# New orders of work in a trunk layer: recurrence, attention, FFN and final norm

## The edit

- Recurrence: the factor `1/sqrt(mean + eps)` was Ln and Exp on ScalarE; it is now Sqrt on ScalarE, placed after the Square of the gates beside the other Sqrt, and a reciprocal on VectorE (`dve_rs`). The copies of the short convolution for chunks 2 and 3 of each tile go from VectorE to ScalarE. On VectorE the work on memory tokens and the scaling of `w_in` rows come ahead of the next tile's evictions.
- Attention: the normalisation of the probabilities goes from GpSimd to VectorE (`dve_pn`); the squares of tiles 3 and 4 go from ScalarE to GpSimd (`pool_sq`); the output product of the last tile is set between the first score products; the norm products of tiles 6 and 7 are put into the next tile's work; `w_q` is loaded in two column halves with a semaphore each.
- FFN: the first up product of a step comes before the first down products of the step before, on TensorE, and the first hidden product before the residual sums on VectorE.
- Last steps: in steps 27 to 29 the down products and residual sums are made in one block; the final norm's products of tiles 0 to 2 and half of tile 3 go to GpSimd (`pool_fin`), each as two instructions; each final norm has a factor buffer of its own (`rsf`); the last norm sum waits for each squared chunk by itself.

Declarations of semaphores are left out of the diff.

```diff
@@ -119,6 +119,7 @@
         rsn = XTB[1].bitcast(F32)[:, 1640:2050]
+        rsf = [XTB[1].bitcast(F32)[:, 410 * i:410 * i + 410] for i in range(5)]
@@ -278,7 +279,10 @@
             W, g = TW[t], 4 * t + j
-            h.wait_ge(s_lxb, g + 1)
+            if j < 2:
+                h.wait_ge(s_lxb, 2 * t + j + 1)
+            else:
+                h.wait_ge(s_lxa, 2 * t + j - 1)
             if j == 0:
@@ -407,10 +411,8 @@
                 h.wait_ge(s_hT, 4 * (n - 2 - OWN0 + 1))
-            h.activation(out=rsb[n % 2][:, 0:W], in_=SSB(n)[:, 0:W], func=AF.Ln, scale=1.0 / D,
+            h.activation(out=rsb[n % 2][:, 0:W], in_=SSB(n)[:, 0:W], func=AF.Sqrt, scale=1.0 / D,
                          bias=epsc[:, 0:1]).then_inc(s_ln_x, 1)
-            h.wait_ge(s_ln_x, n + 1)
-            h.activation(out=rsb[n % 2][:, 0:W], in_=rsb[n % 2][:, 0:W], func=AF.Exp, scale=-0.5).then_inc(s_rsb, 1)
@@ -435,6 +437,11 @@
                                  bias=SM(S_HCLA, j)).then_inc(s_a, 1)
+                    if j < 2:
+                        h.wait_ge(s_c, g + 3)
+                        h.wait_ge(s_i, g + 1)
+                        h.activation(out=lxb[g % 2][:, 0:W], in_=PS[3 + (g + 2) % 3][:, 0:W],
+                                     func=AF.Copy).then_inc(s_lxa, 1)
                     if own(t):
@@ -456,18 +463,12 @@
                                      func=AF.Copy).then_inc(s_kvA, 1)
-                for n in RS_AT(t):
-                    act_rs(h, n)
-                if t == 3:
-                    h.wait_ge(s_ssm, 1)
-                    h.activation(out=rsm[:, :], in_=RB("ssm", 0)[:, 0:256], func=AF.Ln, scale=1.0 / D,
-                                 bias=epsc[:, 0:1]).then_inc(s_lnm, 1)
-                    h.wait_ge(s_lnm, 1)
-                    h.activation(out=rsm[:, :], in_=rsm[:, :], func=AF.Exp, scale=-0.5).then_inc(s_rsm, 1)
                 h.wait_ge(s_a, 4 * t + 4)
...
                 h.activation(out=omb[:, :, 0:W], in_=ab[p][:, :, 0:W], func=AF.Square).then_inc(s_a2, 1)
+                for n in RS_AT(t):
+                    act_rs(h, n)
                 h.wait_ge(s_a2, t + 1)
@@ -475,6 +476,12 @@
                              bias=SM(S_HM2, mi)).then_inc(s_sq, 1)
+                if t == 3:
+                    h.wait_ge(s_ssm, 1)
+                    h.activation(out=rsm[:, :], in_=RB("ssm", 0)[:, 0:256], func=AF.Ln, scale=1.0 / D,
+                                 bias=epsc[:, 0:1]).then_inc(s_lnm, 1)
+                    h.wait_ge(s_lnm, 1)
+                    h.activation(out=rsm[:, :], in_=rsm[:, :], func=AF.Exp, scale=-0.5).then_inc(s_rsm, 1)
                 if own(t):
@@ -534,6 +541,11 @@
+        def dve_rs(h, n):
+            W = TW[n]
+            h.wait_ge(s_ln_x, n + 1)
+            h.reciprocal(out=rsb[n % 2][:, 0:W], in_=rsb[n % 2][:, 0:W]).then_inc(s_rsb, 1)
+
         def dve_zx(h, t, j):
@@ -587,11 +600,9 @@
                     dve_st(h, t, 0)
-                    dve_lx(h, t, 2)
                     dve_scan(h, t - 1, 0)
...
                     dve_st(h, t, 1)
-                    dve_lx(h, t, 3)
                     dve_scan(h, t - 1, 1)
@@ -614,6 +625,8 @@
                     dve_gc(h, n, 2)
+                    for r in RS_AT(t):
+                        dve_rs(h, r)
                     if n + 1 < NT:
@@ -641,33 +652,12 @@
                             dve_xsq(h, 4, i)
+                    for r in RS_AT(t):
+                        dve_rs(h, r)
                     dve_zx(h, n, 0)
...
                 dve_scan(h, t - 1, 3)
-                nx = t + 2 if t < 2 else t + 3
-                dve_zx(h, n, 2)
-                if n < OWN0:
-                    dve_xsq(h, nx, 0)
-                dve_lx(h, n, 0)
-                if n < OWN0:
-                    dve_xsq(h, nx, 1)
-                dve_zx(h, n, 3)
-                if n < OWN0:
-                    dve_xsq(h, nx, 2)
-                    dve_xsq(h, nx, 3)
-                dve_lx(h, n, 1)
-                if KV(t, 1) is not None:
-                    dve_kv(h, KV(t, 1))
-                if n + 1 == OWN0:
-                    dve_hT(h, OWN0)
-                if n == OWN0:
-                    for j in range(3):
-                        dve_gc(h, n, j)
-                    dve_hT(h, n + 1)
-                    dve_gc(h, n, 3)
-                    for i in range(4):
-                        dve_xsq(h, nx, i)
                 if t == 2:
@@ -681,6 +671,32 @@
                                         op0=ALU.mult).then_inc(s_wgD, 1)
+                nx = t + 2 if t < 2 else t + 3
+                dve_zx(h, n, 2)
+                if n < OWN0:
+                    dve_xsq(h, nx, 0)
+                dve_lx(h, n, 0)
+                if n < OWN0:
+                    dve_xsq(h, nx, 1)
+                dve_zx(h, n, 3)
+                if n < OWN0:
+                    dve_xsq(h, nx, 2)
+                    dve_xsq(h, nx, 3)
+                dve_lx(h, n, 1)
+                if t > 2:
+                    for r in RS_AT(t):
+                        dve_rs(h, r)
+                if KV(t, 1) is not None:
+                    dve_kv(h, KV(t, 1))
+                if n + 1 == OWN0:
+                    dve_hT(h, OWN0)
+                if n == OWN0:
+                    for j in range(3):
+                        dve_gc(h, n, j)
+                    dve_hT(h, n + 1)
+                    dve_gc(h, n, 3)
+                    for i in range(4):
+                        dve_xsq(h, nx, i)
             for j in range(4):
@@ -749,6 +765,8 @@
+        RSN = lambda n: rsn if n < 10 else rsf[n - 10]
+
         def act_sq(h, n, ms=range(8)):
@@ -764,17 +782,30 @@
+        SQN = lambda n: 8 * n + 8 if n < 3 else 8 * n - 8
+
+        def pool_sq(h, n):
+            for m in range(8):
+                h.wait_ge(s_xadd, 8 * n + m + 1)
+                if m == 0:
+                    h.wait_ge(s_q, 8 * (n - 1))
+                h.tensor_tensor(out=nrm_dst(n, m), in0=nrm_src(n, m), in1=nrm_src(n, m), op=ALU.mult).then_inc(s_sqnP, 1)
+
         def pe_ssn(h, n, bank):
-            h.wait_ge(s_sqn, 8 * n + 8)
+            if n in (3, 4):
+                h.wait_ge(s_sqnP, 8 * (n - 2))
+            else:
+                h.wait_ge(s_sqn, SQN(n))
             mm(h, PS[bank][:, 0:TU], [(ones1[:], nrm_dst(n, m)) for m in range(8)]).then_inc(s_ssn, 1)
...
         def act_rsn(h, n, bank):
+            r = RSN(n)
             h.wait_ge(s_ssn, n + 1)
-            if n > 0:
+            if 0 < n < 10:
                 h.wait_ge(s_hn, 8 * n)
-            h.activation(out=rsn, in_=PS[bank][:, 0:TU], func=AF.Ln, scale=1.0 / D, bias=epsc[:, 0:1]).then_inc(s_lnn, 1)
+            h.activation(out=r, in_=PS[bank][:, 0:TU], func=AF.Ln, scale=1.0 / D, bias=epsc[:, 0:1]).then_inc(s_lnn, 1)
             h.wait_ge(s_lnn, n + 1)
-            h.activation(out=rsn, in_=rsn, func=AF.Exp, scale=-0.5).then_inc(s_rsn, 1)
+            h.activation(out=r, in_=r, func=AF.Exp, scale=-0.5).then_inc(s_rsn, 1)
@@ -782,7 +813,7 @@
                 out = nrm_src(n, m) if n >= 10 else nrm_dst(n, m)
-                h.scalar_tensor_tensor(out=out, in0=nrm_src(n, m), scalar=P(g, m), in1=rsn, op0=ALU.mult,
+                h.scalar_tensor_tensor(out=out, in0=nrm_src(n, m), scalar=P(g, m), in1=RSN(n), op0=ALU.mult,
                                        op1=ALU.mult).then_inc(s_hn, 1)
@@ -830,14 +861,14 @@
-        def pe_outp(h, u):
+        def pe_outp(h, u, ms=range(8)):
             if u == 0:
...
             h.wait_ge(s_mixC, 4 * u + 4)
-            for m in range(8):
+            for m in ms:
                 o = 8 * u + m
@@ -879,8 +910,8 @@
-        def dve_xadd(h, u):
-            for m in range(8):
+        def dve_xadd(h, u, ms=range(8)):
+            for m in ms:
                 if m == 0:
@@ -926,6 +957,8 @@
                         h.wait_ge(d_wq, 32)
+                    if m == 4:
+                        h.wait_ge(d_wqb, 32)
                     if m < 4:
@@ -993,9 +1026,10 @@
             pe_S(h, 0, (0, 1))
-            pe_q(h, 1, range(4))
+            pe_outp(h, 4, range(4))
             pe_S(h, 0, (2, 3))
-            pe_q(h, 1, range(4, 8))
+            pe_outp(h, 4, range(4, 8))
+            pe_q(h, 1, range(8))
             for u in range(5):
@@ -1059,17 +1093,15 @@
             act_exp(h, 0, 1)
-            evac_q(h, 1, (1, 3))
+            act_sq(h, 2, range(4))
             act_exp(h, 0, 2)
             act_exp(h, 0, 3)
-            evac_q(h, 1, (5, 7))
-            act_sq(h, 2)
+            act_sq(h, 2, range(4, 8))
+            evac_q(h, 1, (1, 3, 5, 7))
             for u in range(5):
...
                 act_rsn(h, (2, 4, 6, 7, 8)[u], 7)
-                if u == 0:
-                    act_sq(h, 3)
                 if u < 4:
@@ -1077,8 +1109,6 @@
                     evac_q(h, u + 2, (1, 3, 5, 7))
-                if u == 0:
-                    act_sq(h, 4)
                 act_sq(h, 5 + u)
@@ -1109,49 +1139,60 @@
             evac_q(h, 0, (0, 2, 4, 6))
```

(120 more changed lines are left out.)

## What the kernel has to compute

```python
def rms_norm(x, g):
    return x * lax.rsqrt(jnp.mean(x * x, axis=-1, keepdims=True) + EPS) * g

h = rms_norm(x, mix_norm_g)
lru_x, lru_gate, conf_a, conf_b = jnp.split(h @ w_in, [512, 1024, 1536], axis=-1)
lru_x = causal_dwconv(lru_x, lru_conv_w, lru_conv_b)        # 4 taps
r = sigmoid(lru_x @ blockdiag(w_a) + b_a); i = sigmoid(lru_x @ blockdiag(w_x) + b_x)
a = exp(-8 * r * softplus(-lam)); u = sqrt(1 - a * a) * i * lru_x
y_lru = scan(h_t = a_t * h_(t-1) + u_t) * gelu(lru_gate)
c = causal_dwconv(conf_a * sigmoid(conf_b), conf_conv_w, conf_conv_b)   # 31 taps
c = silu(layer_norm(c, g, b))
x = x + concat([y_lru, c]) @ w_out

h = rms_norm(x, xa_norm_g); m = rms_norm(mem, mem_norm_g)   # mem: 256 tokens
x = x + softmax((h @ w_q) @ k.T / 16) @ v @ w_o             # 4 heads of 256; k, v = m @ w_kv

g, u = split(rms_norm(x, ffn_norm_g) @ w_up)                # 3072 channels each
g = causal_dwconv(g, ffn_conv_w, ffn_conv_b)                # 3 taps
x = x + (gelu(g) * u) @ w_down
return rms_norm(x, final_norm_g)
```

## The kernel as it stood

| what | number |
|---|---|
| time, median of 3 (lowest to highest) | 1447.51 us (1446.41 to 1451.77) |
| the profiled execution's own time, its span | 1445.49 us, 1444.0 us |
| spans of the eight cores | 1429.4 to 1444.0 us |
| TensorE matmul busy | 1257.8 us, 87% |
| VectorE, ScalarE, GpSimd busy | 874.0, 658.8, 267.8 us (61%, 46%, 19%) |

### Profiler output for the unedited kernel

One profiled execution on the slowest core, in us unless ns is written; L12 is line 12 of the kernel. 1 busy time (PEld: TensorE's weight loads), 2 busy tenths in 40 slices (PEclk: granted clock), 3 DMA queues, 4 the chain that ended last, 5 costly groups with the idle time before them and its releaser, 6 DMA issues.

```text
span 1444.0 us, 21720 instructions; the slowest of 8 cores (1429.4 to 1444.0 us)
## 1 busy us (share of the span) xinstructions
PE 1257.8 (87%) x6760; PEld 653.2 (45%) x6760; DVE 874.0 (61%) x1496; ACT 658.8 (46%) x1103; POOL 267.8 (19%) x343
## 2 busy tenths in 40 slices
PE   3778798879999989989889978999999999999875
PEld 1223343334444545545555544555555555555432
DVE  4686887776665423433557556666666666666566
ACT  1768796746557524423555543222222222223453
POOL 3223343321146200002424530010010100100000
PEclk9999899989999999999999999999999999999988
DMA  9737472301100570051000541032050310500024
GB/s 122 108 59 117 70 113 45 38 11 25 25 1 1 93 199 1 1 98 20 1 1 1 88 67 22 1 49 41 1 88 1 58 31 1 88 1 1 18 77 140
DMA packets 54446, 69.45 MB, mean 48 GB/s; under 512 B 1856, under 2 KB 44992, under 8 KB 54336
## 3 DMA queue, kind: packets, MB, share of 16 engines
q0 software_dynamic: 43552, 51.12, 23.6%
q1 hardware_dynamic: 10784, 16.95, 4.0%
HBM read 110.80 MB, written 8.39 MB: 83 GB/s over the span
## 4 chain that ended last, share of the span: by engine, by line
PE 68%; DVE 11%; issue 8%; ACT 6%; DMA 5%; POOL 1%; DVEq 1%; ACTq 0%; POOLq 0%
PE ps L180 65%; DMA WS<-w_out 2%; DVE mx L1088 2%; DMA WS<-w_in 1%; DVE RX L785 1%; PE ps L286 1%; ACT KVR L1260 1%; DVE WS L1295 1%; DMA WS<-w_q 1%; DVE RX L506 1%; DVE RX L491 1%; PE ps L290 1%; DVE XTB L535 1%; ACT WS L449 1%; DVE TMP L549 1%
## 5 line engine op out<-in xcount | busy, mean ns | idle before, releaser
L180 PE MATMUL ps<-WS,XTB 128*128 128x410 bf16 x1270 | 247.8, 342 | 51.0 <-DVE WS L1295 32.1
L180 PE MATMUL ps<-WS 128*128 128x410 bf16 (+1 forms) x1398 | 258.2, 340 | 9.3 <-DMA WS<-w_q 4.8
L1255 ACT ACTIVATE KVR<-ps,pvs 128x410 f32<-128x410 f32 x120 | 83.0, 692 | 312.5 <-PE ps L180 312.5
L180 PE MATMUL ps<-XTB,WS 128*128 128x416 bf16 (+2 forms) x1024 | 220.7, 369 | 1.6 <-DVE WS L1437 1.6
L180 PEld LDWEIGHTS ps<-WS,XTB 128*128 128x128 bf16 x1270 | 122.6, 98 | 160.5 <-issue 70.2
L180 PEld LDWEIGHTS ps<-WS 128*128 128x128 bf16 x1398 | 136.8, 98 | 120.8 <-issue 16.4
L180 PE MATMUL ps<-MIXR,WS 128*128 128x410 bf16 (+2 forms) x992 | 186.4, 334 | 5.4 <-DMA WS<-w_out 5.4
L180 PE MATMUL ps<-TMP,WS 128*128 128x410 bf16 (+1 forms) x864 | 167.5, 340 | 4.0 <-DVE RX L1107 4.0
L180 PEld LDWEIGHTS ps<-XTB,WS 128*128 128x128 bf16 x1024 | 101.4, 102 | 108.6 <-issue 28.3
L1295 DVE TENSOR_TENSOR WS<-KVR,ps 128x410 bf16<-128x410 f32 x120 | 68.9, 574 | 112.9 <-ACT KVR L1260 110.0
L180 PEld LDWEIGHTS ps<-MIXR,WS 128*128 128x128 bf16 x992 | 96.3, 97 | 80.9 <-issue 8.2
(11 more groups left out here) (153 smaller groups left out, 1409.8 us busy)
## 6 DMA issues: line engine op xcount, KB each, us to landing
WS<-w_up POOLq DMA_DIRECT2D x24, 512.0 KB, 8.5
XTB<-xT POOLq DMA_DIRECT2D x22, 512.0 KB, 9.8
RX<-xT SPq DMA_DIRECT2D x5, 1640.0 KB, 29.3
y<-RX SPq DMA_DIRECT2D x16, 410.0 KB, 3.1
XTB<-w_down POOLq DMA_DIRECT2D x6, 1024.0 KB, 15.9
XTB<-xT POOLq DMA_DIRECT2D x10, 416.0 KB, 7.6
WS<-w_kv POOLq DMA_DIRECT2D x4, 1024.0 KB, 10.6
WS<-w_in POOLq DMA_DIRECT2D x4, 512.0 KB, 13.6
```

The source lines that it names most:

```text
L180: ins = h.matmul(out, l, r, start=(i == 0), stop=(i == len(pairs) - 1))
L1255: h.activation(out=acc[k % 4], in_=PS[k % 3][:, 2:2 + TU], func=AF.Identity, scale=P("fcw", 48 + hc), bias=P("fcb", hc)).then_inc(s_aff, 1)
```

## Timing with the edit

The edit cost 2.2% of the run time.

| | before | changed |
|---|---|---|
| time, median | 1446.96 us | 1480.55 us (1477.16 and up) |
| ratio, 95% interval | | 1.0219 (1.0184 to 1.0255) |
| profiled execution, its span | 1445.49, 1444.0 us | 1477.16, 1475.6 us |

The changed kernel is 2.2% slower (1.0219 times 1446.96 is 1478.7 us), against a forecast of 4.5% faster.

What follows compares the result with a forecast made beforehand. The FFN was taken as the largest part, paced by TensorE. FFN steps -24, last steps -15, tail -7, attention -14 and recurrence -5 us sum to -65 us: about 1382 us, range 1360 to 1412.

Steps and rivals of the forecast that it cites:

- the recurrence's term: Recurrence: ScalarE loses a table load and an activation per tile, VectorE gains a reciprocal priced at 0.7 us; -5 us.
- strongest way to a slower kernel: Recurrence: reciprocal over 4 us, with copies each of 16 tiles grows 5 us, FFN waits only move; 1460 us, slower 0.03.
- The copies on ScalarE: Recurrence: ScalarE gains two copies of 0.6 us and stands in front of the gate products; within the -5 us.
- The FFN's steady steps: FFN, 26 steps: an up product set between closes a gap of about 1 us per step on TensorE; -24 us.
- The last steps and the tail: FFN end: norm products to GpSimd take 5 us from each of three steps, -15 us; tail from 1416 us, -7 us.
- Attention and the halved load of `w_q`: Attention, 640 to 900 us: scaling on VectorE, squares off ScalarE and the halved 4.8 us `w_q` wait; -14 us.

## Review

### Why the prediction was wrong

The measured outcome was 1480.55 us, 2.2% slower; the forecast was 1382 us, 4.5% faster.

**The main cause.** The recurrence lost 86 us, and two things made it: VectorE's reciprocal, and a collision of VectorE with GpSimd. The rest of the change won 55 us: with the whole recurrence as before and the rest kept the kernel took 1397 and 1403 us, some 48 us less than before.

The reciprocal of 512 columns takes 3.34 us on VectorE, 53 us in all for 17 reciprocals. With the factor put back to Ln and Exp the changed kernel took 1433.3 us, 45 us less; with each reciprocal cut to 64 columns it took 1442.9 us, 36 us less. TensorE waited 58.2 us for the evictions behind the reciprocal (43.5 and, in the first three tiles, 14.7 us), where it had waited 31.6 us for them; with the collision taken out 54.2 us of that stayed.

The collision is this. GpSimd's four multiplies of a tile wait for ScalarE's Sqrt of the gates. In the changed kernel that Sqrt ended 3.2 us or more ahead of them, not 0.2 to 0.6 us as in nine of eleven tiles of the kernel before. Then GpSimd, and no longer VectorE, won where the two meet: VectorE's squares of x stood still until the four multiplies had ended. Two squares took 6.60 us in place of 1.28 us, their mean rose from 907 to 1488 ns, and TensorE waited 55.8 us, not 18.9 us, for the copies that stand behind them on VectorE. With one wait added, which holds GpSimd back until the squares are done, the changed kernel took 1418.7 us, 60 us less and 2.1% below the kernel before; the same wait gave the kernel before 22 us. So some 38 us of collision came new with the change. With one wait that only makes the Sqrt late again, the changed kernel took 1437.7 us, 41 us less, with the squares at 895 ns; the only square that still stood was in the one tile of these eleven without that wait.

38 and 45 make 83 of the 86 us. With both taken out the kernel took 1376.6 us, 5.0% faster than before. That this lies so near the forecast 1382 us is in part luck: the wait also takes out the collision that the kernel before had, and against the kernel before with the same wait (1426 us) the gain is 50 us, not the forecast 65 us.

What made the Sqrt early is shown in part. Without Ln, Exp and their table load ahead of it, ScalarE came from the start of the copy of a tile's key product to the end of the Sqrt in 6.16 us, not 8.96 us (one tile of each kernel). With Sqrt and reciprocal alone put into the kernel before, the Sqrt ended 2.2 us or more ahead in ten of eleven tiles and nine squares stood: that part of the change is enough. But it isn't needed: with Ln and Exp put back in the changed kernel the lead was still 1.0 to 1.6 us in most tiles, eleven squares stood, and GpSimd's wait was worth 57 us.

**The step that failed** was the recurrence's term, forecast at -5 us, where the recurrence lost 86 us. It priced the reciprocal of 512 columns at 0.7 us because the one of 4 columns took no longer than a plain operation of 4. At 4 columns nearly all of either is a fixed part. The durations of this study lie on a line: 543 ns at 64 columns, 2742 at 416, 3339 at 512, that is (3339 - 543) / 448 = 6.2 ns a column on a fixed 144 ns, and at 4 columns 169 ns, where 171 to 178 ns were measured. The second fault of the same term was to book the table load and the activation saved on ScalarE as a gain: they brought the Sqrt forward, which helped to set off the collision, and the collision had no term at all. The two rows of `w_in` that VectorE scales ahead of two evictions were counted at their 3.1 us; in the changed kernel they took 1.12 us, because they no longer ran beside GpSimd's multiplies. The prediction's strongest way to a slower kernel named the reciprocal, at over 4 us with the copies adding to it, and gave "slower" a chance of 0.03; the direction was right, the collision was not in it, and its second half (the waits of the FFN only moving) did not come.

The Trainium skill, on the page "ScalarE: Activation LUTs", section "What it computes", recommends VectorE's reciprocal together with ScalarE's Sqrt in place of ScalarE's own inverse root, for accuracy; the trace adds the price. Ln and Exp took 0.69 and 0.63 us of ScalarE and a table load of 1.28 us per tile, where Sqrt and reciprocal took 0.69 us of ScalarE and 3.34 us of VectorE, the engine that TensorE waited for most.

**What the prediction didn't see** is that GpSimd and VectorE hold each other up. The trace of before had the sign: the squares, one instruction of nearly one size, have a median of 678 ns and a longest of 6152 ns.

```profile
L491 DVE TENSOR_TENSOR RX<-XTB x68: 574/678/6152, 17.1 to 387.8; 128x1024 bf16<-128x1024 bf16 x44, 128x832 bf16<-128x832 bf16 x20, 128x960 bf16<-128x960 bf16 x4
```

That is the view of one line of the kernel before (count: shortest/median/longest ns, first and last start in us). The Trainium skill states the rule on the page "SBUF — State Buffer", section "Who interferes with whom": a VectorE instruction with two inputs in SBUF and a GpSimd instruction that reads SBUF exclude each other, and the later to issue stands until the other is through. The trace agrees that the loser stands for the whole stretch, here four multiplies; which one is first isn't told by the starts in the trace (squares that began 0.5 us before the first multiply went either way) but went, with few exceptions, by how long GpSimd had been released. The reciprocal and the evictions from PSUM, with one input in SBUF at most, ran beside GpSimd at their usual length (3.35 us beside the multiplies in the changed kernel with the wait).

**A stall costs twice.** In the recurrence the mean granted clock of TensorE fell from 0.94 to 0.87, and its busy time for the same work rose from 397.6 to 421.5 us. Five matmuls of 512 columns took 2.40 us at the lower level (1.2 GHz, granted 0.50) after a wait of 3.43 us in the changed kernel; five in the kernel before took 1.34 us at the higher (2.4 GHz, granted 0.99). With the factor put back and GpSimd's wait the clock was 0.96 and the busy time 392.5 us.

**The copies on ScalarE** were forecast to put ScalarE in front of the gate products. They did: it waited 90.3 us for the short convolution there, in 27 waits (59.7 us in 13 in the kernel before). But it cost nothing that counts: with the factor put back and GpSimd's wait, the recurrence with the copies and VectorE's new order ended at 459 to 465 us on the eight cores (first issue of the load of `w_out`). The kernel before with the same wait reached that point at 464 to 470 us on the six cores whose clock stayed at 0.956 or more.

**The FFN's steady steps**, forecast at -24 us from an up product set before the down products: right, with 22.0 us measured (460.00 to 438.00 us for the same stretch). The wait for the hidden product fell from 24.3 us (in 25 waits) to none, and the gap did not move elsewhere: between 954 and 1392 us TensorE was busy 437.76 of 438.00 us, where before it was busy 435.67 of 460.00 us.

**The last steps and the tail**, forecast at -15 and -7 us: the steps came 5.4 us closer each (19.07 us, from 24.50 us). From the restart of TensorE in the FFN to the end the gain was 38.8 us against 46 us forecast; 16.8 us of it lie in the last steps and the tail, against 22. A part of what is missing lies at the very end: GpSimd took 2.5 us for each of its 28 norm products (two instructions), where VectorE had taken 0.57 us, and was busy with them from 1394.4 to 1463.8 us, so that the last outputs could only be sent then. VectorE's last 12 norm products took 0.92 us each beside it and ended at 1462.5 us. That the end was bound by GpSimd is read from the chain of waits; it wasn't tried.

```profile
1451.38 11.07 DVE L816 SCALAR_TENSOR_TENSOR RX<-RX,pvs,XTB 128x410 f32<-128x410 f32 x12
...
1461.09 1.64 POOL L1377 TENSOR_SCALAR RX<-RX,pvs 128x410 f32<-128x410 f32 x1
...
1462.88 0.91 POOL L1380 TENSOR_TENSOR RX<-RX,XTB 128x410 f32<-128x410 f32 x1
```

**Attention and the halved load of `w_q`**, forecast at -14 us, gave 15.7 us (5.4 up to the first query product, whose wait of 4.8 us is gone, and 10.4 behind it). What each part of it gave wasn't tried.

**Still open.** With Ln and Exp put back at their new place in the changed kernel the squares still collided (a mean of 1580 ns). Whether the copies or the new order of VectorE's work brought that about wasn't tried. The lead of the Sqrt isn't the whole rule either: two pairs (one in the changed kernel, one in the kernel before with the reciprocal alone) ran free though the Sqrt ended 10.4 and 2.6 us ahead, and with Ln and Exp put back one square stood at a lead of only 0.38 us.

### What to carry to other kernels

Price an operation at the size at which it will run: a tiny instance shows the fixed part alone. Ask of work taken off an engine what its earlier end releases: here ScalarE, done earlier, let GpSimd loose on VectorE. Where VectorE sets the pace, keep its instructions with two SBUF inputs clear of GpSimd's by a wait on GpSimd's side, which here cost GpSimd mostly 1 to 2 us a tile; that wait was worth 22 us even in the kernel before, and 57 to 63 us in three others.

### What the runs showed of the hardware

- VectorE's reciprocal in float32: 543 ns at 64 columns, 2742 at 416, 3339 at 512; 6.2 ns a column.
- A bf16 square of 1024 columns that loses against GpSimd's four float32 multiplies of 512 ends after all four: 6.60 us for a pair, while the line's median stayed at 681 ns. With the Sqrt made late a few squares were held for less, 1.15 to 1.76 us each.
- Which engine won went mostly by when the other was released, not by the starts in the trace. In the kernel before and the changed one, no square stood in nine tiles with the Sqrt 0.2 to 0.6 us ahead of the first multiply, and one stood in 12 of 13 tiles with 1 us or more; with Ln and Exp put back in the changed kernel one stood at 0.38 us too.
- When GpSimd lost it gave little: its four multiplies took 5.99 and 5.84 us in the two tiles shown, not 4.93 us.
- VectorE's scaling of two bf16 rows of 1536 columns took 3.15 us beside GpSimd's multiplies and 1.12 us clear of them.
